# Expert weights of the second block: ring slots of half the rows with all columns

## The chip, the cores and the metric

One core of a Trainium2 chip runs the whole program in one launch. The metric is the device time of that launch in microseconds (us). All arithmetic is in float32.

## The reference

Two transformer blocks follow one another on 512 tokens of width 1024. The first has one layer with a gated mixture of 32 small experts. The second has two layers; each ends in an "expert choice" feed-forward with 16 experts, of which each takes its best 64 tokens:

```python
def expert_choice_ffn(xn, w_router, w_gate, w_up, w_down):
    B, S, D = xn.shape                                   # 1, 512, 1024
    cap = EC_CAPACITY * S // N_EXPERTS                   # 64 tokens of each expert
    aff = jax.nn.softmax((xn @ w_router).astype(jnp.float32), axis=-1)
    g, idx = lax.top_k(aff.swapaxes(1, 2), cap)
    bidx = jnp.arange(B)[:, None, None]
    xs = xn[bidx, idx]
    hid = jax.nn.silu(jnp.einsum('becd,edf->becf', xs, w_gate)) * jnp.einsum('becd,edf->becf', xs, w_up)
    y = jnp.einsum('becf,efd->becd', hid, w_down) * g[..., None].astype(xn.dtype)
    return jnp.zeros_like(xn).at[bidx, idx].add(y)
```

Every expert has three matrices of 1024 x 1024 float32 (4.19 MB each, 12.58 MB in all), read once from memory: 16 experts in each of 2 layers.

## The kernel before

Weights pass through a ring in SBUF with six slots (`slot[0]` to `slot[5]`), each of 16 KB in every one of 128 partitions, 2.10 MB. One slot holds 8 row blocks (k = 0 to 7, 128 rows each, one row per partition) by 512 columns. An expert of the second block fills the ring exactly: `EXPERT` (L516) lists gate in slots 0 and 1, up in 2 and 3, down in 4 and 5, in each case the left and the right half of the columns. A load (`load2`, L503) so moves 1024 pieces of 2 KB, since a row of a matrix is 4 KB long and half of it is wanted.

SP, the sync engine, issues all these loads in one queue and in order. Before each it waits until TensorE has done with what the slot held (`released`, L518): both gate slots are free after the gate product of the expert before, both up slots after its up product (each product counts `gu` up by one), both down slots after its down product (`dn`).

TensorE takes the experts in pairs (`pair2` in the tensor block, L1040 onward). Both experts' tokens are gathered by one product with a one-hot matrix (`gather`, L769 and L695) while the pair before is at work, 64 + 64 rows in a 128-row tile. For j = 0 and 1: `landed` waits for both slots of gate, then `columns` (L753 to L760) makes the gate product; the same for up; then for j = 1 the gather for the next pair; `turn_hidden` (L771) transposes the hidden tile once VectorE has formed it from ScalarE's silu and the up product; after ScalarE has copied the transposed tile out of PSUM, `columns` makes the down product. After j = 1 `scatter` (L782 to L790) adds both experts' rows to `h` through VectorE.

In `columns` a matrix is 8 steps over k. A step has two matmuls that differ in the half of the columns; their outputs have 64 rows each and lie in the two halves of a PSUM bank's partitions, so that they use the left and the right 64 columns of the array and run together. The order is k outside, half inside. The profile counts each of these float32 matmuls as two records, so one matrix is x32 and a pair of experts x192.

ScalarE (`hidden`, L1132; `pair2`, L1176) and VectorE (`expert_pair`, L1420) wait on counts of `gu` and `dn`. After the last expert of layer 0 the same slots take the next layer's input and output projections (`w_in2`, `w_out2`), by `load2` in pieces of at most 2 KB.

Of the kernel before, what the change touches and what calls it, by code (L numbers as in the profile page):

```python
# [13 lines left out]
P = 128  # L14
# [3 lines left out]
K = D // P  # L18
# [6 lines left out]
C = 64  # L25

RING = 6
SLOT_COLS = K * 512
# [8 lines left out]
NE2 = 16  # L37
# [158 lines left out]
def build(nc, a, out):  # L196

    with ExitStack() as ctx:
# [13 lines left out]
        def spread(ap, axis, n):  # L212
# [18 lines left out]
        h = split(h_sb[:, :], t=T)  # L231
        xT = split(x_sb[:, :], k=K)
        slot = [split(ring[:, i * SLOT_COLS:(i + 1) * SLOT_COLS], k=K) for i in range(RING)]
        ident, ones, upto, iota, rank, token = (base[:, slice(*BASE_AT[n])] for n in (
            "ident", "ones", "upto", "iota", "rank", "token"))

# [222 lines left out]
        @block.sync  # L459
        def _(sp):  # L460
            for half in range(2):
                ks = slice(4 * half, 4 * half + 4)
                sp.dma_start(xT[:, ks], a["xT"].rearrange("(k p) s -> p k s", p=P)[:, ks]).then_inc(x_in[half].sem, 16)
                sp.dma_start(slot[0][:, ks], w_in1[:, ks, 0:512]).then_inc(x_in[half].sem, 16)
            for i in range(1, 5):
                sp.dma_start(slot[i], w_in1[:, :, 512 * i:512 * i + 512]).then_inc(landed1[i], 16)
            sp.dma_start(h, a["x"][0].rearrange("(t p) d -> p t d", p=P)).then_inc(h_in.sem, 16)
            sp.dma_start(slot[5], w_out1[:, :, 0:512]).then_inc(landed1[5], 16)
            sp.wait_ge(proj1.sem, 1 + last_of(PROJ1, "qk", 3))
            sp.dma_start(slot[0], w_out1[:, :, 512:1024]).then_inc(landed1[0], 16)  # L470

            def load(s, kind, e, e4):
                if kind == "gu":
                    sp.dma_start(slot[s], w_gu1[:, e4 * 4 + e]).then_inc(landed1[s], 16)  # L474
                else:
                    sp.dma_start(ring[:, s * SLOT_COLS:(s + 1) * SLOT_COLS].rearrange("p (c d) -> p c d", d=D),
                                 w_dn1[:, bass.ds((e4 * 4 + e) * 2, 4)]).then_inc(landed1[s], 16)

            sp.wait_ge(proj1.sem, len(PROJ1))
            for s, kind, e in SET1[:4]:  # L480
                load(s, kind, e, 0)
            sp.wait_ge(wo1_mm.sem, 2 * T)
            for s, kind, e in SET1[4:]:
                load(s, kind, e, 0)

            def next_set(run, e4):

                for s, kind, e in SET1:
                    if kind == "gu":
                        sp.wait_ge(ex1["gu"].sem, ex1["gu"].at((run - 1) * 2 + (e // 2 + 1)))  # L490
                    else:
                        sp.wait_ge(ex1["dn"].sem, ex1["dn"].at((run - 1) * 4 + (e + 2)))
                    load(s, kind, e, e4)

            with sp.Fori(1, RUNS1) as e4:
                next_set(e4, e4)
            sp.wait_ge(places1.sem, 1)
            n_rounds = sp.value_load(rounds_i[0:1, 0:1], min_val=1, max_val=S // C)
            with sp.If(n_rounds > 1):
                with sp.Fori(1, n_rounds) as r:  # L500
                    with sp.Fori(0, RUNS1) as e4:
                        next_set(r * RUNS1 + e4, e4)

            def load2(s, w, i, half, n=512):
                sp.dma_start(slot[s][:, :, 0:n], w[:, i, :, half:half + n]).then_inc(landed2[s], 16)


            for s, w, (c0, n) in [(i, w_in2, c) for i, c in enumerate(IN2)] + [(4, w_out2, (0, 512)),
                                                                               (5, w_out2, (512, 512))]:
                if SET1_OF[s] == "gu":  # L510
                    sp.wait_ge(ex1["gu"].sem, ex1["gu"].at(n_rounds * (RUNS1 * 2)))
                else:
                    sp.wait_ge(ex1["dn"].sem, ex1["dn"].at(n_rounds * (RUNS1 * 4)))
                load2(s, w, 0, c0, n)

            EXPERT = ((w_gate2, 0), (w_gate2, 512), (w_up2, 0), (w_up2, 512), (w_down2, 0), (w_down2, 512))  # L516

            def released(s, e):  # L518

                if s < 4:  # L520
                    sp.wait_ge(ex2["gu"].sem, ex2["gu"].at((e - 1) * 2 + (s // 2 + 1)))
                else:
                    sp.wait_ge(ex2["dn"].sem, ex2["dn"].at(e))

            def layer(l):
                for s, (w, half) in enumerate(EXPERT):
                    if s < 4:
                        used = 1 + max(i for i, g in enumerate(PROJ2) if g[0] in SLOT_OF2[s])
                        sp.wait_ge(proj2.sem, proj2.at(used, l))
                    else:  # L530
                        sp.wait_ge(wo2_mm.sem, wo2_mm.at(2 * T, l))
                    load2(s, w, l * NE2, half)
                with sp.Fori(1, NE2) as e:
                    for s, (w, half) in enumerate(EXPERT):
                        released(s, l * NE2 + e)
                        load2(s, w, l * NE2 + e, half)

            with sp.Fori(0, LAYERS - 1) as l:
                layer(l)
                for s, (c0, n) in enumerate(IN2):  # L540
                    released(s, (l + 1) * NE2)
                    load2(s, w_in2, l + 1, c0, n)
                for s in (4, 5):
                    released(s, (l + 1) * NE2)
                    load2(s, w_out2, l + 1, 512 * (s - 4))
            layer(LAYERS - 1)
            for t in range(T):
                sp.wait_ge(fin_ready.sem, t + 1)
                sp.dma_start(out[0, t * P:(t + 1) * P, :], fin_o[:, t, :]).then_inc(stored.sem, 16)
            sp.wait_ge(stored.sem, 16 * T)  # L550
# [140 lines left out]
        def _(pe):  # L691
# [62 lines left out]
            def columns(o, halves):  # L754

                for i in range(len(halves[0])):
                    for n, pairs in enumerate(halves):
                        lhs, rhs = pairs[i]
                        mm = pe.matmul(o[C * n:C * n + C, :], lhs, rhs, start=(i == 0), stop=(i == len(pairs) - 1))  # L759
                return mm  # L760

            def gather(X, it):
# [190 lines left out]
            with pe.Fori(0, LAYERS) as l:  # L953
# [89 lines left out]
                def pair2(pair, last):  # L1043
# [4 lines left out]
                    for j in range(2):  # L1048
                        def landed(s, j=j):
                            pe.wait_ge(landed2[s], (l * PER_SLOT2 + pair * 2 + (j + 2)) * 16)  # L1050

                        for which in range(2):
                            landed(2 * which)
                            landed(2 * which + 1)
                            columns(bank[2 + which], [[(xs[:, k, C * j:C * j + C], slot[2 * which + half][:, k, :])
                                                       for k in range(K)] for half in range(2)])\
                                .then_inc(X["gu"].sem, 1)
                        if j and not last:
                            gather(X, it + 1)
                        turn_hidden(X, it * 2 + j, 4)  # L1060
                        if j:
                            turn_gates(X, it)
                        landed(4)
                        landed(5)
                        pe.wait_ge(X["hT_ok"].sem, X["hT_ok"].at(it * 2 + (j + 1)))
                        columns(bank[4 + j], [[(hidT[:, c * P + C * fh:c * P + C * fh + C],
                                                slot[4 + half][:, 4 * fh + c, :])
                                               for fh in range(2) for c in range(4)] for half in range(2)])\
                            .then_inc(X["dn"].sem, 1)
                    scatter(X, it)  # L1070

                gather(ex2, l * (NE2 // 2))
# [6 lines left out]
        def _(act):  # L1079
# [51 lines left out]

            def hidden(X, n, per, w):  # L1132

                act.wait_ge(X["gu"].sem, X["gu"].at(n * per + 1))
                act.activation(silu[:, 0:w], bank[2][:, 0:w], ACT.Silu).then_inc(X["silu"].sem, 1)  # L1135
                act.wait_ge(X["hT"].sem, X["hT"].at(n + 1))
                act.activation(hidT[:, 0:w], bank[2][:, 0:w], ACT.Copy).then_inc(X["hT_ok"].sem, 1)  # L1137
# [37 lines left out]

            def pair2(it):  # L1176
                for j in range(2):
                    hidden(ex2, it * 2 + j, 2, 512)
                    if j:
                        gates(ex2, it)  # L1180
                    act.wait_ge(ex2["dn"].sem, ex2["dn"].at(it * 2 + (j + 1)))
                    for half in range(2):
                        ins = act.activation(ys[C * j:C * j + C, half * 512:(half + 1) * 512],  # L1183
                                             bank[4 + j][C * half:C * half + C, :], ACT.Copy)
# [112 lines left out]
        def _(dve):  # L1297
            v = dve
# [125 lines left out]
            def expert_pair(X, it, e, gain, last):  # L1424
# [4 lines left out]
                    v.wait_ge(X["selg"].sem, X["selg"].at(it + 1))  # L1429
                    choose(X, it + 1, e + 2)  # L1430
                for n in (it * 2, it * 2 + 1):
                    v.wait_ge(X["gu"].sem, (n + 1) * 2)
                    v.wait_ge(X["silu"].sem, n + 1)
                    v.tensor_tensor(hid, silu, bank[3][:, :], ALU.mult).then_inc(X["hid"].sem, 1)  # L1434
                if not last:
# [454 lines left out]
```

## Time and profile before

| | |
|---|---|
| device time, median of 3 runs | 2482.55 us (2479.55 to 2483.45) |
| the profiled execution, device time | 2477.16 us |
| its span, first to last instruction | 2475.4 us |
| TensorE matmul busy | 2137.1 us (86%) |
| DMA, mean over the span | 234 GB/s, 578.15 MB |
| loads of the second block's expert matrices | 192, 2048 KB each |

A row of the page's 40 slices stands for 61.9 us. The first block ends near 650 us; the second block's expert stages lie at about 1036 to 1554 us (layer 0) and 1942 to 2460 us (layer 1). A group such as "PE L759 MATMUL ... x32" is consecutive instructions of one line; the square brackets behind it give the idle time of the engine just before and what ended it. DMA transfers, when several are queued, share 16 DMA engines.

### The profile page before, as it was taken

How to read it: one execution, taken by the hardware profiler on the slowest of the kernel's cores; microseconds unless marked ns; L12 is line 12 of the kernel's file. 1: busy time of each engine (PE TensorE's matmuls, PEld its weight loads, DVE VectorE, ACT ScalarE, POOL GpSimd, SP SyncE). 2: the span in 40 equal slices, each digit the busy share in tenths (PEclk: the TensorE clock that was granted, in tenths of full speed). 3: DMA queues.
4: the chain of work that ended last, by engine and by line, in shares of the span. 5: the costliest groups of instructions: out<-in, count | busy, mean ns of one | idle time of the engine just before them, and what ended most of it. 6: DMA issues, size and time to landing. Idle time of an engine off the chain costs nothing.

```text
span 2475.4 us, 24569 instructions
## 1 busy us (share of the span) xinstructions
PE 2137.1 (86%) x9256; PEld 1052.2 (43%) x9256; DVE 626.9 (25%) x1280; ACT 425.9 (17%) x888; POOL 91.0 (4%) x121
## 2 busy tenths in 40 slices
PE   7997977876399999699989898899998799998996
PEld 3445433332235764344434443346763344443442
DVE  2224421110542552311111111333542111111112
ACT  0023011111111451111011100212441011010101
POOL 1000001110000000000000000000000000000000
PEclk9999979898699999899999999999999899999998
DMA  9031259998512010399999999402012599999995
GB/s 324 0 129 44 85 192 396 390 379 314 218 55 86 12 16 2 132 379 387 383 387 387 387 387 388 165 34 83 1 17 90 187 379 387 384 387 378 387 387 219
DMA packets 273679, 578.15 MB, mean 234 GB/s; under 512 B 7825, under 2 KB 11985, under 8 KB 273217
## 3 DMA queue, kind: packets, MB, share of 16 engines
q1 hardware_dynamic: 263344, 547.64, 60.1%
q0 software_dynamic: 9168, 25.30, 3.6%
q10 hardware_dynamic: 1088, 4.19, 0.4%
q8 instruction: 46, 0.75, 0.1%
q14 instruction: 33, 0.26, 0.0%
HBM read 572.91 MB, written 12.58 MB: 237 GB/s over the span
## 4 chain that ended last, share of the span: by engine, by line
PE 53%; issue 26%; DMA 14%; DVE 4%; ACT 1%; SPq 1%; DVEq 0%; ACTq 0%; POOLq 0%; POOL 0%
PE bank L695 29%; PE bank L759 12%; DMA ring<-in_w_gate_up 6%; DMA ring<-in_w_up 6%; PE bank L732 4%; PE bank L790 2%; PE bank L738 2%; PE bank L721 2%; PE bank L710 1%; SPq L474 1%; DMA ring<-in_w_in 1%; DVE h L1695 0%; ACT probs L1118 0%; DVE small L1370 0%; DMA arena<-rows_y 0%
## 5 line engine op out<-in xcount | busy, mean ns | idle before, releaser
L759 PE MATMUL bank<-ring,arena 128*64 128x512 f32 x3840 | 877.6, 613 | 117.1 <-DMA ring<-in_w_gate_up 42.9
L759 PEld LDWEIGHTS bank<-ring,arena 128*64 128x64 f32 x3840 | 312.2, 141 | 648.1 <-issue 647.0
L695 PE MATMUL bank<-xT_or_o,ring 128*128 128x512 f32 (+1 forms) x528 | 231.5, 593 | 0.0
L695 PE MATMUL bank<-arena 128*128 128x128 f32 (+4 forms) x1228 | 172.2, 298 | 5.4 <-DVE arena L1410 4.8
L1434 DVE TENSOR_TENSOR arena<-arena,bank 128x512 f32<-128x512 f32 x32 | 22.0, 687 | 611.7 <-PE bank L759 611.7
L695 PEld LDWEIGHTS bank<-arena 128*128 128x128 f32 (+1 forms) x1228 | 149.1, 196 | 46.6 <-issue 42.5
L695 PE MATMUL bank<-ring,arena 128*128 128x512 f32 x352 | 154.5, 601 | 3.5 <-issue 3.5
L695 PEld LDWEIGHTS bank<-xT_or_o,ring 128*128 128x128 f32 (+1 forms) x528 | 97.3, 185 | 130.1 <-issue 127.9
L695 PE MATMUL bank<-arena,probs 128*128 128x128 f32 x1040 | 145.4, 278 | 0.6 <-ACT probs L1130 0.6
L790 PE MATMUL bank<-arena 128*128 128x512 f32 x256 | 122.7, 617 | 22.0 <-ACT arena L1183 22.0
L732 PE MATMUL bank<-arena 96*128 96x512 f32 (+4 forms) x320 | 138.1, 514 | 2.3 <-DVE arena L1772 1.6
L1441 DVE TENSOR_TENSOR h<-h,bank 128x512 f32<-128x512 f32 x128 | 87.9, 687 | 183.3 <-PE bank L790 183.3
L695 PEld LDWEIGHTS bank<-arena,probs 128*128 128x128 f32 x1040 | 128.5, 191 | 4.1 <-ACT probs L1130 2.1
L695 PEld LDWEIGHTS bank<-ring,arena 128*128 128x128 f32 x352 | 67.9, 193 | 89.1 <-issue 89.1
L738 PE MATMUL bank<-base,probs 128*128 128x128 f32 x520 | 86.6, 279 | 20.0 <-ACT probs L1118 16.9
L738 PEld LDWEIGHTS bank<-base,probs 128*128 128x128 f32 x520 | 61.5, 140 | 95.4 <-ACT probs L1118 60.6
L695 PE MATMUL bank<-ring,xT_or_o 128*128 128x512 f32 (+1 forms) x256 | 97.4, 539 | 0.0
L1137 ACT ACTIVATE arena<-bank 128x512 f32<-128x512 f32 x32 | 19.1, 597 | 396.7 <-PE bank L773 396.7
L1118 ACT ACTIVATE probs<-probs,small 128x384 f32<-128x384 f32 (+3 forms) x112 | 67.9, 606 | 98.9 <-DVE small L1339 98.7
L790 PEld LDWEIGHTS bank<-arena 128*128 128x128 f32 x256 | 39.4, 188 | 106.2 <-DVE h L1441 62.9
L1135 ACT ACTIVATE arena<-bank 128x512 f32<-128x512 f32 x32 | 19.1, 597 | 354.9 <-PE bank L759 354.9
L1183 ACT ACTIVATE arena<-bank 64x512 f32<-64x512 f32 x64 | 37.9, 592 | 225.2 <-PE bank L759 224.8
(267 smaller groups left out, 1368.9 us busy)
## 6 DMA issues: line engine op xcount, KB each, us to landing
ring<-in_w_down SPq DMA_DIRECT2D x80, 2048.0 KB, 18.3
ring<-in_w_gate SPq DMA_DIRECT2D x64, 2048.0 KB, 14.5
ring<-in_w_up SPq DMA_DIRECT2D x64, 2048.0 KB, 18.2
ring<-in_w_gate_up SPq DMA_DIRECT2D x32, 2048.0 KB, 21.5
ring<-in_w_in SPq DMA_DIRECT2D x8, 2048.0 KB, 19.8
ring<-in_w_out SPq DMA_DIRECT2D x6, 2048.0 KB, 20.0
arena<-rows_y ACTq DMA_DIRECT2D x4, 1024.0 KB, 12.9
tables<-in_second_const POOLq DMA_DIRECT2D x3, 1328.0 KB, 9.2
```

The lines of the kernel that those rows point to most:

```text
L474: sp.dma_start(slot[s], w_gu1[:, e4 * 4 + e]).then_inc(landed1[s], 16)
L695: mm = pe.matmul(o, lhs, rhs, start=(i == 0), stop=(i == len(pairs) - 1))
L710: mm = pe.transpose(bank[c][:, t * P:(t + 1) * P], src[:, t, c * P:(c + 1) * P], ident)
L721: mm = pe.matmul(o, lhs, rhs, start=(k == 0), stop=(k == K - 1))
L732: pe.matmul(bank[u % 2][:, 0:k1 - k0], q[:, t * P:(t + 1) * P], k[:, k0:k1], start=True, stop=True).then_inc(sg["score"].sem, 1)
L738: mm = pe.transpose(bank[2 + (u - 1) % 2][:, c * P:(c + 1) * P], prob[(u - 1) % 2][:, c * P:(c + 1) * P], ident)
L759: mm = pe.matmul(o[C * n:C * n + C, :], lhs, rhs, start=(i == 0), stop=(i == len(pairs) - 1))
L790: pe.matmul(bank[6 + g % 2][:, :], selgT[:, t * P:(t + 1) * P], ys[:, half * 512:(half + 1) * 512], start=True, stop=True).then_inc(X["sca ...
L1118: act.activation(p, p, ACT.Exp, bias=negmax[:, u:u + 1], scale=-1.0, accum_out=total[:, u:u + 1]).then_inc(sg["prob"].sem, 1)
L1183: ins = act.activation(ys[C * j:C * j + C, half * 512:(half + 1) * 512], bank[4 + j][C * half:C * half + C, :], ACT.Copy)
L1434: v.tensor_tensor(hid, silu, bank[3][:, :], ALU.mult).then_inc(X["hid"].sem, 1)
L1441: v.tensor_tensor(hs, hs, bank[6 + g % 2][:, :], ALU.add).then_inc(X["added"].sem, 1)
```

## The change

In the second block's experts a slot holds 4 row blocks with all 1024 columns: slots 0 and 1 hold the upper and the lower half of the rows of gate, 2 and 3 of up, 4 and 5 of down. The same six loads of 2.10 MB are issued for each expert in the same order, now of 512 pieces of 4 KB. The product `wide` runs the same matmuls in the same order as `columns` did, in two parts (k = 0 to 3 and k = 4 to 7); TensorE waits for a part's slot ahead of the part, and each part counts `gu` or `dn` up by one at its last matmul, on which SP frees that slot alone. The two matmuls of one step read their 2 KB from the two halves of one 4 KB row, where before they read from two slots. ScalarE and VectorE wait for the same points of the work as before, under new counts. The first block, the projections of the second and their loads stay as they are.

```diff
+        krows = [split(ring[:, i * SLOT_COLS:(i + 1) * SLOT_COLS], k=K // 2) for i in range(RING)]
...
-            EXPERT = ((w_gate2, 0), (w_gate2, 512), (w_up2, 0), (w_up2, 512), (w_down2, 0), (w_down2, 512))
+            EXPERT = ((w_gate2, 0), (w_gate2, 1), (w_up2, 0), (w_up2, 1), (w_down2, 0), (w_down2, 1))
+
+            def load_rows(s, w, i, part):
+                sp.dma_start(krows[s], w[:, i, part * (K // 2):(part + 1) * (K // 2), :]).then_inc(landed2[s], 16)
 
             def released(s, e):
                 if s < 4:
-                    sp.wait_ge(ex2["gu"].sem, ex2["gu"].at((e - 1) * 2 + (s // 2 + 1)))
+                    sp.wait_ge(ex2["gu"].sem, ex2["gu"].at((e - 1) * 4 + (s + 1)))
                 else:
-                    sp.wait_ge(ex2["dn"].sem, ex2["dn"].at(e))
+                    sp.wait_ge(ex2["dn"].sem, ex2["dn"].at((e - 1) * 2 + (s - 3)))
...
-                        load2(s, w, l * NE2 + e, half)
+                        load_rows(s, w, l * NE2 + e, part)
...
+            def wide(o, part, lhs, s0):
+
+                for k in range(4 * part, 4 * part + 4):
+                    for half in range(2):
+                        mm = pe.matmul(o[C * half:C * half + C, :], lhs[k],
+                                       krows[s0 + part][:, k - 4 * part, half * 512:(half + 1) * 512],
+                                       start=(k == 0), stop=(k == K - 1))
+                return mm
...
                         for which in range(2):
-                            landed(2 * which)
-                            landed(2 * which + 1)
-                            columns(bank[2 + which], [[(xs[:, k, C * j:C * j + C], slot[2 * which + half][:, k, :])
-                                                       for k in range(K)] for half in range(2)])\
-                                .then_inc(X["gu"].sem, 1)
+                            for part in range(2):
+                                landed(2 * which + part)
+                                wide(bank[2 + which], part, [xs[:, k, C * j:C * j + C] for k in range(K)],
+                                     2 * which).then_inc(X["gu"].sem, 1)
...
-                        landed(4)
-                        landed(5)
                         pe.wait_ge(X["hT_ok"].sem, X["hT_ok"].at(it * 2 + (j + 1)))
-                        columns(bank[4 + j], [[(hidT[:, c * P + C * fh:c * P + C * fh + C],
-                                                slot[4 + half][:, 4 * fh + c, :])
-                                               for fh in range(2) for c in range(4)] for half in range(2)])\
-                            .then_inc(X["dn"].sem, 1)
+                        for part in range(2):
+                            landed(4 + part)
+                            wide(bank[4 + j], part, [hidT[:, c * P + C * fh:c * P + C * fh + C]
+                                                     for fh in range(2) for c in range(4)], 4)\
+                                .then_inc(X["dn"].sem, 1)
...
-                act.wait_ge(X["gu"].sem, X["gu"].at(n * per + 1))
+                act.wait_ge(X["gu"].sem, X["gu"].at(n * per + per // 2))
...
-                    v.wait_ge(X["gu"].sem, (n + 1) * 2)
+                    v.wait_ge(X["gu"].sem, (n + 1) * 4)
```

## Rows read from the trace of the kernel before

**Rows 1.** The page's 40 slices of the span: DMA share in tenths, GB/s.

```profile
DMA  9031259998512010399999999402012599999995
GB/s 324 0 129 44 85 192 396 390 379 314 218 55 86 12 16 2 132 379 387 383 387 387 387 387 388 165 34 83 1 17 90 187 379 387 384 387 378 387 387 219
```

**Rows 2.** The chain of waits in two pairs of layer 0: start, duration, what.

```profile
1050.99 18.09 DMA ring<-in_w_up
...
1182.78 17.32 DMA ring<-in_w_up
```

**Rows 3.** Waits of TensorE in 1030 to 1560 us: total, times, longest.

```profile
PE bank L759 <- DMA ring<-in_w_up: 20.1, 8, 3.8
...
PE bank L759 <- DMA ring<-in_w_gate: 0.7, 1, 0.7
```

**Rows 4.** The same in 1930 to 2462 us (layer 1).

```profile
PE bank L759 <- DMA ring<-in_w_up: 20.7, 8, 3.2
```

**Rows 5.** Stretches of one pair: busy us (x count) by engine, clock, DMA share, GB/s.

```profile
1232.00:1298.00 66.00, 59.50 (x284) 26.26 (x284) 8.94 (x14) 6.53 (x10) 0.00 (x0) 0.97 1.05 387
1298.00:1362.00 64.00, 59.14 (x288) 26.15 (x286) 9.96 (x15) 6.53 (x10) 0.00 (x0) 1.00 1.05 387
...
2268.00:2332.00 64.00, 59.36 (x287) 26.43 (x286) 10.08 (x16) 6.53 (x10) 0.00 (x0) 1.00 1.03 378
```

**Rows 6.** Timeline of TensorE in one whole pair: start, us, what, [idle before <- by].

```profile
1168.32 13.95 PE L759 MATMUL bank<-ring,arena 128*64 128x512 f32 x64
...
1184.49 13.95 PE L759 MATMUL bank<-ring,arena 128*64 128x512 f32 x64 [0.78 <-ACT arena L1137]
1200.23 7.09 PE L759 MATMUL bank<-ring,arena 128*64 128x512 f32 x32 [1.78 <-DMA ring<-in_w_up]
...
1215.88 7.09 PE L759 MATMUL bank<-ring,arena 128*64 128x512 f32 x32 [0.34 <-ACT arena L1137]
...
1231.94 0.65 PE L759 MATMUL bank<-ring,arena 128*64 128x512 f32 x2
```

**Rows 7.** The same timeline where the two stages begin and end.

```profile
1036.53 13.96 PE L759 MATMUL bank<-ring,arena 128*64 128x512 f32 x64 [1.68 <-DVE arena L1416]
...
1492.09 13.95 PE L759 MATMUL bank<-ring,arena 128*64 128x512 f32 x64
...
1516.04 7.09 PE L759 MATMUL bank<-ring,arena 128*64 128x512 f32 x32 [0.68 <-DMA ring<-in_w_gate]
1526.88 8.78 PE L759 MATMUL bank<-ring,arena 128*64 128x512 f32 x32 [3.75 <-DMA ring<-in_w_up]
...
1546.34 7.67 PE L790 MATMUL bank<-arena 128*128 128x512 f32 x16 [1.37 <-ACT arena L1183]
...
1567.64 7.11 PE L721 MATMUL bank<-xT_or_o,ring 128*128 128x512 f32 x16
...
1941.66 13.95 PE L759 MATMUL bank<-ring,arena 128*64 128x512 f32 x64 [1.66 <-DVE arena L1416]
...
2452.14 7.67 PE L790 MATMUL bank<-arena 128*128 128x512 f32 x16 [1.38 <-ACT arena L1183]
```

**Rows 8.** Stretches with loads of one kind queued (columns as in Rows 5).

```profile
34.00:38.00 4.00, 4.00 (x11) 1.75 (x10) 0.66 (x1) 0.00 (x0) 1.80 (x1) 1.00 1.05 387
...
42.00:46.00 4.00, 4.00 (x10) 1.72 (x10) 0.39 (x1) 0.00 (x0) 0.00 (x0) 1.00 1.03 410
...
619.00:622.00 3.00, 0.00 (x0) 0.00 (x0) 0.00 (x0) 0.90 (x1) 0.00 (x0) 0.50 1.05 400
```

**Rows 9.** DMA issues and queue of the page: count, KB each, us to landing; packets, MB.

```profile
q1 hardware_dynamic: 263344, 547.64, 60.1%
...
ring<-in_w_gate SPq DMA_DIRECT2D x64, 2048.0 KB, 14.5
...
h<-in_x SPq DMA_DIRECT2D x1, 2048.0 KB, 19.8
```

**Rows 10.** SP's timeline in the first pair of layer 0: its first gate loads.

```profile
1043.81 1.02 SPq L505 DMA_DIRECT2D ring<-in_w_gate  x2
```

More of the change, by code:

```diff
@@ L514, in _ @@
                 load2(s, w, 0, c0, n)
-            EXPERT = ((w_gate2, 0), (w_gate2, 512), (w_up2, 0), (w_up2, 512), (w_down2, 0), (w_down2, 512))
+            EXPERT = ((w_gate2, 0), (w_gate2, 1), (w_up2, 0), (w_up2, 1), (w_down2, 0), (w_down2, 1))
+            def load_rows(s, w, i, part):
+                sp.dma_start(krows[s], w[:, i, part * (K // 2):(part + 1) * (K // 2), :]).then_inc(landed2[s], 16)
             def released(s, e):
                 if s < 4:
-                    sp.wait_ge(ex2["gu"].sem, ex2["gu"].at((e - 1) * 2 + (s // 2 + 1)))
+                    sp.wait_ge(ex2["gu"].sem, ex2["gu"].at((e - 1) * 4 + (s + 1)))
                 else:
-                    sp.wait_ge(ex2["dn"].sem, ex2["dn"].at(e))
+                    sp.wait_ge(ex2["dn"].sem, ex2["dn"].at((e - 1) * 2 + (s - 3)))
             def layer(l):
-                for s, (w, half) in enumerate(EXPERT):
+                for s, (w, part) in enumerate(EXPERT):
                     if s < 4:
@@ L531, in layer @@
                         sp.wait_ge(wo2_mm.sem, wo2_mm.at(2 * T, l))
-                    load2(s, w, l * NE2, half)
+                    load_rows(s, w, l * NE2, part)
                 with sp.Fori(1, NE2) as e:
-                    for s, (w, half) in enumerate(EXPERT):
+                    for s, (w, part) in enumerate(EXPERT):
                         released(s, l * NE2 + e)
-                        load2(s, w, l * NE2 + e, half)
+                        load_rows(s, w, l * NE2 + e, part)
             with sp.Fori(0, LAYERS - 1) as l:
@@ L1177, in pair2 @@
                 for j in range(2):
-                    hidden(ex2, it * 2 + j, 2, 512)
+                    hidden(ex2, it * 2 + j, 4, 512)
                     if j:
                         gates(ex2, it)
-                    act.wait_ge(ex2["dn"].sem, ex2["dn"].at(it * 2 + (j + 1)))
+                    act.wait_ge(ex2["dn"].sem, ex2["dn"].at(it * 4 + (j + 1) * 2))
                     for half in range(2):
```

## Prediction, made before the changed kernel was built or run

> **What bounds the kernel now.** I read the page's slices first: in both expert stages of the second block (slices 17 to 24 and 32 to 38) the DMA digit is 9 and the rate stands at 387 GB/s again and again, with 378 to 384 in a few slices [rows 1]. A rate that repeats to the third digit is a ceiling, not chance. The chain of waits agrees: in each of the eight pairs of layer 0 it enters a load of the up matrix and stays there for 17 to 20 us (two of the eight are in [rows 2]). The waits show how much of that TensorE stands still: 20.1 + 0.7 us in layer 0 and 20.7 us in layer 1, at most 3.8 us at a time [rows 3, 4]. So the loads bound the stage, and TensorE is right behind them. The timeline shows how near: a pair takes 63.62 us from its first matmul to the next pair's (1168.32 to 1231.94), of which 1.78 us is the wait for up [rows 6]. Without it TensorE's own chain, its short waits for ScalarE and VectorE included, is **61.84 us**. The bytes of a pair, 12 loads of 2.097 MB = 25.17 MB, take 65.0 us at 387 GB/s.
>
> The wait costs a second time. After a wait of more than two microseconds the next product runs in part at the lower of the clock's two levels: 8.78 us instead of 7.09 us behind the wait of 3.75 us [rows 7], and the mean granted clock of a pair's stretch is 0.97 in one pair and 1.00 in the next, 1.00 being 2.4 GHz and the lower level 1.2 GHz [rows 5].
>
> **What TensorE alone would need.** Layer 0 goes from 1036.53 to the last scatter's start at 1546.34, 509.81 us [rows 7]. Seven pairs of 61.84 us are 432.88. The last pair has no gather: 54.25 us (1492.09 to 1546.34) less the waits of 0.68 and 3.75 and less 1.69 for the slowed product is 48.13. The sum is 481.0, so **28.8 us** of layer 0 are the loads' doing: 20.8 us of waits, and the rest, 8.0 us, slowed products. Layer 1 takes 2452.14 - 1941.66 = 510.48 us, so **29.5 us**. Together 58.3 us; that is what a perfect supply would give, and no more.
>
> **The change, part by part.**
>
> *Pieces of 4 KB instead of 2 KB.* The bytes, the six loads and the queue are the same; 192 loads have 512 pieces less each, so queue q1 falls from 263344 packets by 98304 [rows 9]. The trace has one load of exactly the new shape: `h` from `x`, 128 partitions by 4 rows of 4 KB, 2048 KB, also from SP [rows 9]. While such pieces pass, near 42 to 46 us, the rate is 410 GB/s, and 387 a few microseconds earlier, when 2 KB pieces pass; the DMA share is full in both [rows 8]. Another stretch, 4 KB rows from ScalarE's queue mixed with pieces of at most 2 KB, gives 400 [rows 8]. I take 410 by the equal shape and keep 400 as the lower end. A load then takes 2.097 / 0.410 = 5.115 us instead of 5.42, a pair's twelve 61.4 us instead of 65.0. That is just under TensorE's 61.84: **the bound passes from the loads to TensorE**, narrowly.
>
> *A page that gives less.* The rate in the rows rises by 410 / 387, 5.9%. The Trainium skill ("DMA: Bandwidth & Descriptors", section "Why small descriptors are slow (HBM only)") has a fixed cost of about 3 cycles per packet beside one cycle for each 32 bytes. Worked out from it, an estimate: 67 cycles for 2 KB and 131 for 4 KB, so 387 would become 396 GB/s and the sum 44 us instead of 58; the rows speak for more.
>
> *Slots freed singly.* Before, SP could issue the next gate loads 7.1 us after an expert's gate product began (1036.53 to 1043.81 [rows 7, 10]); now the first is free after half of that, 3.6 us. At the other end TensorE needs only the first half of a matrix to begin and the second half 3.6 us later. Each moves the supply by 3.6 us in TensorE's favour. The fixed part of the loads: from the issue at 1043.81 to the end of the wait at 1069.08 are 25.3 us for four loads of 5.42, so 3.6 us for start and landing [rows 2, 10].
>
> *Does the supply keep up over a whole stage?* Expert 0 is in the ring before; the first load is now issued at 1036.53 + 3.6 = 1040.1. The last that TensorE can wait for in time is the second half of the last expert's up, the 88th load (14 experts of 6, then 4). At 410 it has landed at 1040.1 + 88 x 5.115 + 3.6 = 1493.8. TensorE asks for it in the eighth pair 33.8 us after that pair's start (gate and up 13.95, transposes and copy 2.2, down and gate 13.95 [rows 6], half of up 3.6), at 1036.53 + 432.88 + 33.7 = 1503.1. There are 9 us to spare, so the loads come in time down to a rate at which 88 of them take 459.4 us: 402 GB/s. In the first pair the fourth load lands at 1040.1 + 20.5 + 3.6 = 1064.2 and is wanted at 1070.2. Ring order holds the margin: the loads of an expert are freed one by one 20 us before their successors are wanted (gate 0 free at 3.6 us of a pair, the next expert's gate wanted at 23.2, a load and its landing take 8.7 us). At 400 GB/s the 88th lands 2.2 us late in each layer, 4 us together.
>
> *Two parts with a wait between.* 96 products get a wait in their middle in place of a second one at their head, and 96 more increments. The price of a wait that is already met can be read: gate and up in one group with two waits between them are 13.95 us for x64, one product is 7.09 for x32 [rows 6]. The difference is 6.86, so 0.214 us a record on both sides of the waits and no gap. Upper end: 0.34 us, what lies before the down product after ScalarE's copy [rows 6]; 96 times that is 33 us. I take zero, as it is the same instruction at the same kind of place. Queued behind this wait is all of TensorE's work, and SP's frees with it. ScalarE's silu and VectorE's product wait for the same matmul as before: nothing. SP has as many waits and issues as before, each freed no later than before: nothing.
>
> *Behind the stage.* The next layer's projections load in the freed slots. The last expert load would end at about 1504, its six successors 32 us later; TensorE ends the stage near 1517 and needs the first projection some 21 us after that (1546.34 to 1567.64 before [rows 7]), so the first slots are there. What is late next is nothing of DMA: the pair's chain of TensorE, ScalarE and VectorE. If TensorE no longer stands more than 1.4 us at once, its clock should stay up: gaps of 0.78 and 1.38 us occur in every pair, and none of them is followed by a slowed product [rows 6, 7].
>
> **The sum.** 28.8 + 29.5 = 58.3 us off the profiled execution: 2477.2 - 58.3 = 2418.9. The median of the runs is 5.4 us above the profiled one, and nothing in the edit touches that, so 2482.55 - 58.3 = **2424 us**. Where each layer's clock falls by chance and the median's own spread give some 5 us both ways: 2418 to 2430 for this case.
>
> **The rivals.**
> *The rate rises only part of the way, or the middle waits cost.* 396 GB/s puts the 88th load 7 us late in each layer: 58.3 - 14 = 44 us off, 2438. A tenth of a microsecond for each of 96 waits gives 49 off. For it: a single transfer of the new shape in the trace, and 400 in the mixed stretch. Against: 410 is measured with the same queue and shape. 2430 to 2446, chance 0.11.
> *Rate unchanged at 387.* If some other limit than the pieces holds the stream at 387, loads stay the bound and only the finer frees help: the 88th load lands at 1040.1 + 477 + 3.6 = 1520.7, 17.6 us after the time asked, so 28.8 - 17.6 = 11 us in layer 0, 12 in layer 1: 2460. Against it stands the 410 beside 387 in one queue [rows 8]. Chance 0.07. The Trainium skill ("DMA: Bandwidth & Descriptors", section "Specifications") names 512 B as the smallest transfer for line rate, by which 2 KB pieces would be at full rate already and this rival would be the outcome; the rows do not bear it out.
> *The frees don't bind and the pieces don't either* (the edit does nothing for the time): within 0.2% of 2482. The waits of 41.5 us [rows 3, 4] would have to stay with both causes gone. Chance 0.02.
> *Slower: the paired matmuls get in each other's way.* The two matmuls of a step run together, each reading 2 KB; they now read neighbouring halves of one 4 KB row instead of rows 16 KB apart. If such reads collide, every step is longer. There are 768 steps (32 experts x 3 x 8), each 6.86 / 8 = 0.857 us. Up to 0.076 us a step (9%) it only eats the gain of 58.3 us; above that the kernel is slower, with 0.11 us by 26 us: 2509. Nothing in the trace shows these addresses, which is for it; against it, nothing in the trace slows at one distance. Chance 0.05.
>
> **Chances.** The forecast 0.75, the others 0.11, 0.07, 0.02, 0.05. The range from 2418 to 2446 holds the first two, 0.86 less some tails, about 0.8. A measurement of this kernel can tell 0.2%, 5 us, from no change: faster 0.93, within 0.02, slower 0.05.
>
> **What the new profile would show.** Rate: 407 GB/s or so in the stretches of one pair (25.17 MB in 61.84 us) instead of 387; 410 as a ceiling. q1 at 165040 packets. Waits of TensorE for the up loads gone or under 5 us in all. Pairs 61.8 us apart with groups of 7.09 and 13.95 us as before, clock 1.00. Stages of 481 us each. If the pieces don't help, the rate stays at 387 and the pairs at 65 with waits for up. If the middle wait costs, groups break into x16 with idle between them and no DMA named. If reads collide, a group of x32 takes over 7.5 us at clock 1.00. What would make the forecast wrong above all is a stream of 4 KB pieces that does not hold 402 GB/s over 450 us where one load of 2 MB did.

## The result and the profile after

| | before | changed |
|---|---|---|
| device time, median of 4 runs | 2481.63 us (2479.55 to 2483.45) | 2417.14 us (2412.07 to 2418.93) |
| the profiled execution, device time | 2477.16 us | 2418.93 us |
| its span | 2475.4 us | 2417.2 us |
| layer 0, first product to last scatter | 509.81 us | 477.64 us |
| layer 1, the same | 510.48 us | 477.65 us |
| packets of queue q1 | 263344 | 165040 |

The ratio of the runs is 0.9737 (95% interval 0.9719 to 0.9755): 65 us off, where 58 were forecast, and 0.9 us below the forecast's range (2418 to 2446). The kernel before has one run more here (2480.71 us) than when the forecast was made, which lowers its median by 0.9 us. The two expert stages alone account for the gain: 32.17 + 32.83 = 65.0 us.

The page's slices after (DMA share, GB/s), against [rows 1]:

```profile
DMA  9022059999711100269999999512010499999995
GB/s 332 0 95 74 33 183 397 393 384 333 290 51 70 51 9 9 92 275 407 409 410 409 409 410 408 198 68 85 1 16 6 171 408 409 410 410 409 410 409 222
```

The ceiling went from 387 to 409 or 410 GB/s, and it holds over the whole stage. The stretches of one pair (columns as in [rows 5]) say the same, and the granted clock is 1.00 in each:

```profile
1103.00:1164.00 61.00, 57.89 (x285) 24.45 (x284) 9.04 (x14) 6.53 (x10) 0.00 (x0) 1.00 1.02 408
1164.00:1226.00 62.00, 58.89 (x288) 24.52 (x288) 9.88 (x15) 6.53 (x10) 0.00 (x0) 1.00 1.03 410
```

The four largest waits of TensorE in 1030 to 1540 us. The loads of up and gate of [rows 3] are not in the list any more; what is left are the chain's own waits and, in the second line, one behind the stage:

```profile
PE bank L803 <- ACT arena L1194: 11.1, 8, 1.4
PE bank L714 <- DVE arena L1732: 8.3, 1, 8.3
PE bank L770 <- ACT arena L1148: 7.5, 16, 0.7
PE bank L786 <- DVE arena L1445: 7.1, 9, 0.8
```

TensorE's timeline of one pair, against [rows 6]:

```profile
1103.04 13.95 PE L770 MATMUL bank<-ring,arena 128*64 128x512 f32 x64
1117.79 0.66 PE L786 MATMUL bank<-base,arena 128*128 128x128 f32 x4 [0.79 <-DVE arena L1445]
1119.13 20.82 PE L770 MATMUL bank<-ring,arena 128*64 128x512 f32 x96 [0.69 <-ACT arena L1148]
1139.88 7.41 PE L699 MATMUL bank<-arena 128*128 128x128 f32 x64
...
1148.41 7.09 PE L770 MATMUL bank<-ring,arena 128*64 128x512 f32 x32 [0.25 <-ACT arena L1148]
1156.88 7.67 PE L803 MATMUL bank<-arena 128*128 128x512 f32 x16 [1.38 <-ACT arena L1194]
1164.49 1.08 PE L770 MATMUL bank<-ring,arena 128*64 128x512 f32 x4
```

Down, gate and up now run as one group of x96 without a gap. The pair takes 1164.49 - 1103.04 = 61.45 us, and so do all 14 full pairs of the two layers, to 0.01 us. The forecast had 61.84. The two gaps after ScalarE's copy are 0.69 and 0.25 us; they were 0.78 and 0.34 [rows 6].

Between profile and profile only 58.2 us show, since the rest of the program was 6.8 us longer in the execution after: the stage of layer 0 began at 1041.60 instead of 1036.53 us, 1.5 us more lay between the stages and 0.2 behind them. The runs below that have the same first block begin the stage anywhere from 1035.3 to 1041.3 us, so such a shift lies within what executions differ by. Stages are therefore compared by themselves from here on.

### The profile page after: what moved, and what is told of

Its sections match the earlier page's. It is cut to its first block, busy times and chain, and to the rows that moved or that the text cites. A ratio compares the mean times of both kernels' runs of the same rounds, so it can differ in the third digit from the quotient of the medians.

```text
span 2417.2 us, 24657 instructions
## 1 busy us (share of the span) xinstructions
PE 2121.4 (88%) x9256; PEld 1024.4 (42%) x9256; DVE 627.0 (26%) x1280; ACT 425.9 (18%) x888; POOL 91.2 (4%) x121
## 3 DMA queue, kind: packets, MB, share of 16 engines
q1 hardware_dynamic: 165040, 547.64, 58.1%
## 4 chain that ended last, share of the span: by engine, by line
PE 60%; issue 25%; DMA 8%; DVE 4%; ACT 2%; SPq 1%; DVEq 0%; ACTq 0%; POOLq 0%; POOL 0%
PE bank L699 29%; PE bank L770 14%; DMA ring<-in_w_gate_up 6%; PE bank L736 4%; PE bank L763 3%; PE bank L803 3%; PE bank L742 2%; PE bank L725 2%; PE bank L714 1%; DMA ring<-in_w_in 1%; PE bank L828 0%; SPq L477 0%; DVE h L1706 0%; ACT arena L1148 0%; ACT probs L1129 0%
## 5 line engine op out<-in xcount | busy, mean ns | idle before, releaser
L770 PE MATMUL bank<-ring,arena 128*64 128x512 f32 x3072 | 669.8, 594 | 18.1 <-ACT arena L1148 15.0
L770 PEld LDWEIGHTS bank<-ring,arena 128*64 128x64 f32 x3072 | 216.7, 137 | 447.6 <-issue 424.9
L763 PE MATMUL bank<-ring,arena 128*64 128x512 f32 x768 | 186.9, 640 | 55.3 <-DMA ring<-in_w_gate_up 43.8
L763 PEld LDWEIGHTS bank<-ring,arena 128*64 128x64 f32 x768 | 63.4, 147 | 167.9 <-issue 166.8
L1146 ACT ACTIVATE arena<-bank 128x512 f32<-128x512 f32 x32 | 19.1, 598 | 355.5 <-PE bank L770 355.5
```

The source lines that it names most:

```text
L770: mm = pe.matmul(o[C * half:C * half + C, :], lhs[k], krows[s0 + part][:, k - 4 * part, half * 512:(half + 1) * 512], start=(k == 0), stop ...
```

## The experiments

### Pieces without the single frees

```diff
-                    sp.wait_ge(ex2["gu"].sem, ex2["gu"].at((e - 1) * 4 + (s + 1)))
+                    sp.wait_ge(ex2["gu"].sem, ex2["gu"].at((e - 1) * 4 + 2 * (s // 2 + 1)))
-                    sp.wait_ge(ex2["dn"].sem, ex2["dn"].at((e - 1) * 2 + (s - 3)))
+                    sp.wait_ge(ex2["dn"].sem, ex2["dn"].at(e * 2))
...
                             for part in range(2):
                                 landed(2 * which + part)
+                            for part in range(2):
                                 wide(bank[2 + which], part, ...
...
+                        landed(4)
+                        landed(5)
                         pe.wait_ge(X["hT_ok"].sem, ...)
                         for part in range(2):
-                            landed(4 + part)
                             wide(bank[4 + j], part, ...
```

> The changed kernel with the frees of before: 4 KB pieces, but SP waits for the whole product before it loads either slot of a matrix again, and TensorE waits for both slots at the head of each product. Theory A (the 4 KB rate carries the gain; the loads then just keep up): rate 409 to 410 GB/s; first load of a stage 7.2 us after its start, the 88th landed at 7.2 + 450.6 + 3.6 = 461.4 us, asked for at 7 x 61.6 + 30.2 = 461.4, so waits for up of at most some 3 us per layer; stages of 479 to 482 us, device time some 4 to 8 us above the changed kernel: 2421 to 2425. Theory B (the single frees carry the gain): pairs stay near 65 us and stages near 505, device time about 2475.

Measured: 2442.79 us, ratio 0.9841 (0.9818 to 0.9863); stages of 491.58 and 491.55 us. The 4 KB pieces alone bring 18 to 19 us in each layer, and a wait for up is left in every pair. TensorE's timeline and SP's in one pair, and behind them SP's first issue in a pair of the changed kernel that began at 1103.04 us:

```profile
1162.01 13.95 PE L770 MATMUL bank<-ring,arena 128*64 128x512 f32 x64
...
1193.31 7.09 PE L770 MATMUL bank<-ring,arena 128*64 128x512 f32 x32 [1.17 <-DMA ring<-in_w_up]
```

```profile
1169.28 0.93 SPq L520 DMA_DIRECT2D ring<-in_w_gate  x2
```

```profile
1106.89 3.79 SPq L520 DMA_DIRECT2D ring<-in_w_gate  x2
```

My expectation was wrong by about 20 us, and the rows say why. From the first free to up's landing there is one round trip in every pair: the gate slots are free and the next load is issued 7.3 us into the pair (1162.01 to 1169.28; in the changed kernel 3.9 us), four loads of 5.12 us and 3.6 us of start and landing follow, and the up product asks 30.1 us into the pair. 7.3 + 20.5 + 3.6 = 31.4, so by this sum the loads are 1.3 us late in *each* pair, where the row prints 1.17. I had summed the loads of a whole stage against the whole stage, as though they never paused. With a ring of one expert the queue of loads runs low in each pair and fills anew with the first free; the gap can be seen, 379 GB/s in the stretch in which that load starts (248 in its first 2 us) and 410 around it:

```profile
1160.00:1170.00 10.00, 10.00 (x43) 3.38 (x44) 3.39 (x6) 0.60 (x1) 0.00 (x0) 1.00 1.03 410
1170.00:1180.00 10.00, 8.43 (x42) 2.96 (x40) 0.69 (x1) 0.60 (x1) 0.00 (x0) 1.00 0.98 379
1180.00:1190.00 10.00, 10.00 (x50) 4.07 (x48) 0.00 (x0) 1.18 (x2) 0.00 (x0) 1.00 1.02 411
```

### Single frees without the pieces

```diff
-                sp.dma_start(krows[s], w[:, i, part * (K // 2):(part + 1) * (K // 2), :]).then_inc(landed2[s], 16)
+                for h in range(2):
+                    sp.dma_start(krows[s][:, :, h * 512:(h + 1) * 512],
+                                 w[:, i, part * (K // 2):(part + 1) * (K // 2), h * 512:(h + 1) * 512])\
+                        .then_inc(landed2[s], 16)
```

(with the counts of `landed` doubled to match.)

> The changed kernel with 2 KB pieces: each half-matrix load is issued as two DMAs, one for each half of the columns, 1 MB each; slots, frees and products as in the changed kernel. Theory A (piece size sets the rate): 387 GB/s as before, pairs of 65.0 us with waits for up; the 88th load lands 3.6 + 477 + 3.6 = 484 us into the stage, asked for at 464, so stages of 498 to 499 us, 11 to 12 us less than before in each; device time about 2459 (22 to 23 us faster than before). Theory B (the single frees carry the gain): stages near 478, about 2417. If the smaller and more numerous DMAs themselves cost anything, it is slower than 2459.

Measured: 2462.36 us, ratio 0.9923 (0.9898 to 0.9949); stages of 500.49 and 500.33 us, 9.3 and 10.2 us less than before, where 11 to 12 were expected. The first two pairs of each stage take 61.4 us: the supply begins with a lead. The fourth to the seventh take 65.05 to 65.07, which is 25.17 MB at 387 GB/s, with a wait ahead of each half of up:

```profile
1256.36 3.65 PE L773 MATMUL bank<-ring,arena 128*64 128x512 f32 x16 [1.41 <-DMA ring<-in_w_up]
1261.76 3.65 PE L773 MATMUL bank<-ring,arena 128*64 128x512 f32 x16 [1.75 <-DMA ring<-in_w_up]
```

```profile
1225.00:1290.00 65.00, 58.72 (x286) 24.22 (x286) 9.45 (x14) 6.52 (x10) 0.00 (x0) 1.00 1.05 387
```

So the rate is the pieces' doing and not the slots'. The stretch also shows a side gain of the parts: after its two waits of 1.41 and 1.75 us the granted clock is 1.00, where in the kernel before one wait of 2.17 us or more was followed by a lower clock in all pairs but one. Piece size alone gives 18.2 to 18.9 us a layer, frees alone 9.3 to 10.2, both together 32.2 to 32.8: some 4 us more than the sum, as each alone leaves a wait that the other removes. The frees are thus worth about 14 us a layer on top of the pieces; 1.4 us of these belong to the third wait ahead of the down product, which the run with the pieces alone has too (priced below).

### A quarter of the bytes away: what sets the pair now?

At 410 GB/s the loads of a pair take 61.4 us and the pair takes 61.45. By that number alone the loads could still be the bound.

```diff
-                sp.dma_start(krows[s], w[:, i, part * (K // 2):(part + 1) * (K // 2), :]).then_inc(landed2[s], 16)
+                sp.dma_start(krows[s][:, 0:3], w[:, i, part * (K // 2):part * (K // 2) + 3, :]).then_inc(landed2[s], 16)
```

> The changed kernel, but each of the second block's expert loads brings only 3 of its 4 row blocks (1.57 MB instead of 2.10 MB); the products read what was there before for the fourth, so those outputs are not the reference's. A pair's bytes at 410 GB/s then take 46.1 us. Theory A (TensorE's chain sets the pair now): pair 61.45 us and stages 477.6 us as in the changed kernel, to 0.3 us. Rival (the twelve loads, which at 410 GB/s take 61.4 us too, still set it, hidden from the waits): pairs shorter than 61 us.

Measured: pairs of 61.44 and 61.45 us, the first stage 477.62 us, while the DMA engines are busy 0.8 of the time:

```profile
1098.00:1160.00 62.00, 58.89 (x287) 24.65 (x288) 9.83 (x16) 6.52 (x10) 0.00 (x0) 1.00 0.79 304
1160.00:1221.00 61.00, 57.89 (x284) 24.25 (x280) 9.16 (x14) 6.52 (x10) 0.00 (x0) 1.00 0.81 309
```

TensorE's chain sets the pair. That both terms are 61.4 is an accident; it also means that no load can be much slower before it shows.

### The chain of 61.84 us that wasn't: two runs

First the order of the waits at the down product:

```diff
+                        landed(4)
+                        landed(5)
                         pe.wait_ge(X["hT_ok"].sem, X["hT_ok"].at(it * 2 + (j + 1)))
                         for part in range(2):
-                            landed(4 + part)
                             wide(bank[4 + j], part, ...
```

> The changed kernel with one order of before given back: ahead of the down product TensorE waits for both down slots and then for ScalarE's copy, three waits at one matmul; in the changed kernel two waits stand there and the third in the middle of the product. Theory A: the gap from the end of the transposes to the down product goes back from 0.69 / 0.25 us to 0.78 / 0.34, so 0.09 us for each of 32 experts, 61.45 to 61.63 us a pair, stages of 479.1 us, device time 2.9 us more. Rival (the 0.09 us comes from something else, such as where the code lies or how slots are read): gaps stay 0.69 / 0.25 and nothing changes.

Measured: pairs of 61.62 to 61.63 us, stages of 479.07 us, 2419.92 us, ratio 0.9746 (0.9725 to 0.9768). The gaps are the old ones again:

```profile
1174.77 20.82 PE L770 MATMUL bank<-ring,arena 128*64 128x512 f32 x96 [0.78 <-ACT arena L1149]
...
1204.15 7.09 PE L770 MATMUL bank<-ring,arena 128*64 128x512 f32 x32 [0.34 <-ACT arena L1149]
```

Then the kernel before, relieved of its waits for loads by fewer bytes and by nothing else:

```diff
+            def load6(s, w, i, half):
+                sp.dma_start(slot[s][:, 0:6], w[:, i, 0:6, half:half + 512]).then_inc(landed2[s], 16)
...
-                        load2(s, w, l * NE2 + e, half)
+                        load6(s, w, l * NE2 + e, half)
```

> The kernel before, with its column slots and 2 KB pieces, but each of the second block's expert loads brings only 6 of its 8 row blocks; the products read what was there before for the last two, so those outputs are not the reference's. It shows what the old program's TensorE needs when no load is late. The blind forecast read 61.84 us a pair out of a pair with a wait. Theory A (a printed wait counts from a modelled end 0.22 us after the next product could have started, so the subtraction left 0.22 us too much): pair 61.63 us, stages 479.1 us, as with three waits ahead of the down product in the run landed_first. Rival (the column slots themselves cost TensorE something): 61.84 us a pair, stages 481.0 us.

Measured: pairs of 61.61 to 61.63 us, stages of 479.02 us.

```profile
1161.19 13.95 PE L762 MATMUL bank<-ring,arena 128*64 128x512 f32 x64
1175.94 0.66 PE L776 MATMUL bank<-base,arena 128*128 128x128 f32 x4 [0.79 <-DVE arena L1437]
1177.37 20.82 PE L762 MATMUL bank<-ring,arena 128*64 128x512 f32 x96 [0.78 <-ACT arena L1140]
...
1206.75 7.09 PE L762 MATMUL bank<-ring,arena 128*64 128x512 f32 x32 [0.34 <-ACT arena L1140]
...
1222.82 2.37 PE L762 MATMUL bank<-ring,arena 128*64 128x512 f32 x10
```

So the old program needed 61.62 us a pair where I had read 61.84 out of it. Of the difference to the changed kernel, 0.22 us are the way an idle time is printed: a group's end is that of its last, pipelined matmul, about 0.22 us after a next product could have started (x32 lasts 7.09 us, yet each further x32 in a group takes 6.86: 7.09, 13.95, 20.82). The printed wait is that much too short. The other 0.17 us, down to 61.45, come with the waits ahead of the down product, 0.09 us each time, and two of them in a pair. There the old kernel waits for both down slots and then for ScalarE's copy; the changed one waits for the copy first and then for one slot. The old slot layout cost TensorE nothing.

### One wait less still

```diff
                                 landed(2 * which + part)
+                                if which and part:
+                                    landed(4)
                                 wide(bank[2 + which], part, ...
...
                         for part in range(2):
-                            landed(4 + part)
+                            if part:
+                                landed(5)
                             wide(bank[4 + j], part, ...
```

> The changed kernel with the wait for the first down slot moved from the down product's head to the second part of the up product, so that only the wait for ScalarE's copy stands ahead of the down product. Theory A (each wait besides the decisive one at a matmul costs 0.09 us after the release): gap 0.60 / 0.16 us, pair 61.27 us, stages about 476.2 us, 2.9 us less in all. At risk: the fifth load of an expert lands about 1 us before it is now asked for. Rival (the decisive wait's own latency is the floor): gaps stay 0.69 / 0.25.

Measured in one execution: 2418.04 us, pairs of 61.45 us. In three pairs the load that is asked for earlier was late: one of 61.71 us, and the two last pairs with 47.9 and 48.1 us instead of 47.5.

```profile
1118.79 20.82 PE L770 MATMUL bank<-ring,arena 128*64 128x512 f32 x96 [0.69 <-ACT arena L1151]
...
1148.07 7.09 PE L770 MATMUL bank<-ring,arena 128*64 128x512 f32 x32 [0.25 <-ACT arena L1151]
```

The theory of 0.09 us for each wait fell: from three waits at that matmul to two the gap shrinks by 0.09 us, from two to one not at all. Which of two things made the 0.09 us stays open, as no run separates them: the number of waits, or their order. With three waits the decisive one, for the copy, stands last behind two others; with two it stands first.

### The law of the pieces

```diff
-                sp.dma_start(krows[s], w[:, i, part * (K // 2):(part + 1) * (K // 2), :]).then_inc(landed2[s], 16)
+                for h in range(4):
+                    sp.dma_start(krows[s][:, :, h * 256:(h + 1) * 256],
+                                 w[:, i, part * (K // 2):(part + 1) * (K // 2), h * 256:(h + 1) * 256])\
+                        .then_inc(landed2[s], 16)
```

(with the counts of `landed` to match.)

> The changed kernel with each load issued as four DMAs of 512 KB in pieces of 1 KB. It measures the rate against the size of a piece. From 387 GB/s at 2 KB and 410 at 4 KB one packet takes an engine 84.7 and 160 ns; a fixed cost per packet c and a time per 2 KB s give c + s = 84.7, c + 2s = 160, so s = 75.3, c = 9.4 ns. Theory A (that line holds downward): 1 KB takes 47.0 ns, 348 GB/s, a pair 72.3 us, stages about 555 us, device time about 2570. Rival (by the Trainium skill's page DMA: Bandwidth & Descriptors, section Why small descriptors are slow (HBM only): some 3 cycles beside one for each 32 bytes, worked out by us from the 387): 35 against 67 cycles, 370 GB/s, a pair 68 us.

Measured in one execution: 2573.91 us, steady pairs of 72.28 us, and

```profile
1100.00:1170.00 70.00, 60.69 (x285) 24.48 (x284) 9.24 (x15) 6.53 (x10) 0.00 (x0) 0.98 1.10 348
1170.00:1240.00 70.00, 60.39 (x281) 24.07 (x280) 7.70 (x13) 6.53 (x10) 0.00 (x0) 0.95 1.10 348
```

348 GB/s, as worked out from 387 and 410. SP issues four times as many DMAs here, but they do not set the rate: the DMA engines are busy all the time (share 1.10), and a load of 512 KB lands 8.3 us after its issue, over five times the 1.5 us that it takes at 348 GB/s, so several are always queued:

```profile
ring<-in_w_gate SPq DMA_DIRECT2D x256, 512.0 KB, 8.3
```

With 16 engines a piece takes each of them 47.1, 84.7 and 160 ns for 1, 2 and 4 KB: 9.4 ns fixed and 75.3 ns for each 2 KB.

The Trainium skill ("DMA: Bandwidth & Descriptors", section "Why small descriptors are slow (HBM only)") has a fixed cost of about 3 cycles per packet, and one cycle for each 32 bytes. An estimate from it is 67 cycles for 2 KB, of which 3 are 3.8 ns of the 84.7. The fixed cost measured here is about two and a half times that, and the measurement decides. The section "Specifications" of the same page of the Trainium skill names 512 B as the smallest transfer for line rate. Here 1, 2 and 4 KB all have different rates, so the rival built on it is gone.

### A version that beats both: longer pieces in the first block

The first block's experts also wait for their loads, two thirds of them in 2 KB rows. A row there cannot be longer, but a partition can hold eight *neighbouring* rows, which lie together in memory:

```diff
-        w_gu1 = a["w_gate_up"][0].rearrange("g e (k p) f -> p (g e) k f", p=P)
+        w_gu1 = a["w_gate_up"][0].rearrange("g e (p k) f -> p (g e) k f", p=P)
...
-                        mm = pe.transpose(bank[half][:, c * P:(c + 1) * P], xg[q][:, k * P:(k + 1) * P], ident)
+                        mm = pe.transpose(bank[half][:, c * P:(c + 1) * P], split(xg[q], d=P)[:, :, k], ident)
```

> The changed kernel, and in the first block's experts the gate/up matrix laid out with rows 8p to 8p+7 in partition p: its loads become 16 KB contiguous in each partition instead of eight pieces of 2 KB, and the transposes of the gathered tokens read every eighth column. Theory A (the first block is bound by its loads as well, at 2 KB pieces for two thirds of the bytes): at 410 GB/s each of some 28 loads in the loop takes 0.3 us less, 8 to 9 us in all; with still less per-packet cost up to 14 us: 2403 to 2409. Rival (strided reads slow the transposes, or gathers and scatters set the run): within 3 us of 2417 or slower.

Measured: 2397.05 us, ratio to the kernel before 0.9672 (0.9647 to 0.9697), about 20 us less than the changed kernel where 8 to 14 were expected; why it is more was not traced. q1 carries 136368 packets, 32 x 896 fewer than the changed kernel. In the changed kernel the waits of TensorE for these loads are

```profile
PE bank L763 <- DMA ring<-in_w_gate_up: 43.8, 13, 5.5
```

and in this one

```profile
PE bank L763 <- DMA ring<-in_w_gate_up: 25.4, 9, 4.2
```

The waits fell by 18.4 us. The stage of the second block begins at 1016.40 us, where the runs with the old first block have 1035.3 to 1041.6. In the stretches of the first block's loop the rate is 417 to 425 GB/s, gathers and scatters included, where the kernel before has 391 to 396 there. The strided reads of the transposes cost little: a group of x8 on the tokens takes 1.11 to 1.16 us, 1.07 in the changed kernel. Then the down loads as well, two neighbouring rows to a partition:

```diff
-        w_dn1 = a["w_down"][0].rearrange("g e (c p) d -> p (g e c) d", p=P)
+        w_dn1 = a["w_down"][0].rearrange("g e (p c) d -> p (g e) (c d)", p=P)
...
-                    mm = pe.transpose(bank[3][:, c * P:(c + 1) * P], hid[:, c * P:(c + 1) * P], ident)
+                    mm = pe.transpose(bank[3][:, c * P:(c + 1) * P], split(hid[:, 0:F1], d=P)[:, :, c], ident)
```

> The changed kernel with the first block's gate/up loads in 16 KB pieces (as in first_block_16kb) and its down loads in 8 KB pieces (two rows of one expert in a partition). 14 of the 16 down loads stand in the first block's loop; from 410 to some 420 GB/s each takes 0.13 us less: 1 to 3 us beside the 2397 of first_block_16kb, 2394 to 2398. Rival (gathers and scatters now bind the first block, no gain): 2397 or above.

> The changed kernel unchanged, on the same chip in the same rounds, so that the one above can be set beside it: 2412 to 2419 us.

Measured side by side: 2393.83 us, ratio 0.9665 (0.9651 to 0.9678), against 2414.87 us, ratio 0.9739 (0.9725 to 0.9753), for the changed kernel: 21 us less. What the down loads add is not shown: the two medians differ by 3.2 us, and those of the changed kernel itself by 2.3 (2417.14 and 2414.87 us). Two stretches of this loop of the first block with its 8 and 16 KB pieces:

```profile
400.00:420.00 20.00, 18.06 (x94) 8.07 (x93) 2.92 (x14) 4.61 (x8) 3.04 (x3) 1.00 1.01 424
420.00:440.00 20.00, 13.03 (x68) 5.84 (x67) 2.90 (x10) 3.53 (x6) 3.11 (x3) 0.96 1.02 426
```

An estimate from the 9.4 and 75.3 ns of the section before is 422 GB/s for 8 KB and 428 for 16 KB.

## Why the prediction was right or wrong

**The bound before: right.** The loads set the stages: with fewer bytes and nothing else changed, the old kernel's pairs go from some 65 to 61.62 us.

**Rate of the 4 KB pieces: right.** 410 was read from one load of `h`; the stage holds 409 to 410. The lower end of 400 and the rival of a rate risen part of the way did not come, nor did the unchanged rate. That last rival was well priced: the run with single frees at 387 GB/s took 2462.36 us, where 2460 was said.

**"TensorE's own chain is 61.84 us" and "that is what a perfect supply would give, and no more": wrong, the step that failed.** It is 61.62 us for the old program and 61.45 for the new one. The term was mis-sized by 0.39 us in each of 14 pairs and by 0.62 us in each last pair (47.51 us instead of 48.13; it had two waits to subtract, so 0.22 us twice, and the 0.09 us twice): 14 x 0.39 + 1.24 = 6.7 us. 58.3 + 6.7 is the 65.0 measured, and 6.7 of the 7 us by which the median missed 2424. That the profiled execution took 2418.93 us, where 2418.9 was added up for it, is luck: the stages gave 6.7 us more and the rest of the program took 6.8 us longer. I had the row to see the first part in hand: the difference of 6.86 and 7.09 us stands in the prediction, where I used it to price the middle wait and not to correct the waits. The second part I booked as zero when I wrote that two parts with a wait between cost nothing: the gap ahead of the down product shrinks by 0.09 us with the waits that now stand there. The lower end of the range left 6 us for the clock and the median's spread and nothing for a chain read too long; it missed by 0.9 us.

**The wait between two parts: right, it costs nothing.** A group of x96 with waits inside lasts 20.82 us, 96 times 0.2144 and the tail. The upper end of 33 us was far off.

**Single frees: direction right, mechanism wrong.** I credited them with 3.6 us at either end once in a stage and called the supply safe by 9 us at the 88th load. The run with the pieces alone shows a round trip in every pair, which without the single frees is 1.3 us short each time. With them the fourth load is there after 3.6 + 20.5 + 3.6 = 27.7 us and is wanted at 33.7, an estimate of 6 us in hand. The forecast time did not suffer, since with the single frees the supply does keep up; but they are worth about 14 us a layer on top of the pieces, and the prediction counted them as a margin only.

**The clock: right for the changed kernel, too simple for the one before.** No wait above 1.4 us is left in a pair, and the granted clock is 1.00 throughout the pair loops. But "after a wait of more than two microseconds the next product runs in part at the lower" level does not hold in every pair: in the kernel before, the product behind a wait of 2.35 us took its 7.09 us (granted clock 1.00 in 2040 to 2048 us), the one behind 2.17 us took 8.79, and one behind 3.22 us took 9.96:

```profile
1134.91 8.79 PE L759 MATMUL bank<-ring,arena 128*64 128x512 f32 x32 [2.17 <-DMA ring<-in_w_up]
...
2040.39 7.09 PE L759 MATMUL bank<-ring,arena 128*64 128x512 f32 x32 [2.35 <-DMA ring<-in_w_up]
...
2235.48 9.96 PE L759 MATMUL bank<-ring,arena 128*64 128x512 f32 x32 [3.22 <-DMA ring<-in_w_up]
```

**Slower by colliding reads: did not happen.** A product of x32 takes 7.09 us as before, at the same clock, with both reads in one 4 KB row.

## What to carry to other kernels

Before asking for less traffic, ask for longer pieces: here the load stream with one repeating rate was at its piece size's ceiling. The same bytes went from 387 to 410 GB/s in rows of 4 KB, and in the first block, with neighbouring rows put in one partition, from 391 to 396 up to 417 to 426. In a ring, work out the round trip from the first free to the last landing against each turn of the ring, not a sum over the whole stage; halving the unit that is freed shortens it at both ends. When a wait is taken out of a chain on paper, add the matmul's pipelined tail to it (0.22 us here), and leave room in the range on the good side.

## What was not expected of the hardware

The fixed cost of a piece fits one number over a factor of four in size (9.4 ns on an engine; 348, 387 and 410 GB/s). The chain reacts to the waits that stand ahead of one matmul: three with the decisive one last cost 0.09 us more than two with it first, and two cost no more than one. And no wait of up to 1.8 us in the pairs was followed by a slowed product; of those of 2.17 to 3.75 us in the kernel before all but one were, by up to 2.9 us. With 1 KB pieces, waits of 2.37 us stand ahead of half products of 3.65 us and of 5.35 us alike. The length of the wait alone does not tell which, and what else does was not tried.
